# Sixteen places instead of fifteen for the experts' weights, six of them under an earlier event, and the next place from a queue

### What is the reference?

```
N_EXPERTS, TOP_K, D_MODEL, D_EXPERT = 32, 2, 1024, 256
x = x + gate_mix * hybrid_mixer(u)            # merge of the two branches, then w_out
u = modulate(rmsnorm(x, norm_ffn_g))
# router: one group of four, two experts of its eight, weights per token
# each expert: silu(u @ w_gate) * (u @ w_up), then @ w_down
x = x + gate_ffn * sum over the chosen experts of weight * expert(u)
return rmsnorm(x, final_norm_g)
```

### What was edited?

There are 16 places. Six in `BIG` may be filled once the mLSTM's output is done ("mlstm out", 3) and one once the second branch projection is done, where all seven waited for the last addition of the second mixer to the residual. The new place is columns 256 to 511 of each row block of the residual tile `X`; it is written in runs of 256 floats and used for the 32 main experts alone. Places are handed out from a queue: a load takes the first place in it that suits it, and puts the place back at the end with its own last use as the event.

```diff
-UNITS = 15
+UNITS = 16
...
-        for i in range(3):
-            places += [(wr[last[i]][:, UNIT * h:UNIT * h + UNIT], ("slot free", loads[i - 4])) for h in range(2)]
-        places += [(BIG[:, o:o + UNIT], ("x", "mix2", 7)) for o in (0, 2048, 4096, 6144, 12288, 14336, 16384)]
+        places += [(BIG[:, o:o + UNIT], ("mlstm out", 3)) for o in (0, 2048, 4096, 6144, 12288, 14336)]
+        places += [(wr[last[0]][:, UNIT * h:UNIT * h + UNIT], ("slot free", loads[-4])) for h in range(2)]
+        places.append((BIG[:, 16384:16384 + UNIT], ("branch proj", 1, 7)))
+        places.append((X[:, :, 256:512], ("merged 2", 7)))
+        places += [(wr[last[i]][:, UNIT * h:UNIT * h + UNIT], ("slot free", loads[i - 4])) for i in (1, 2) for h in range(2)]
         places.append((wr[last[3]][:, 0:UNIT], ("slot free", loads[-1])))
...
-        place_of = {load: m % UNITS for m, load in enumerate(eloads)}
-        def place_free(e, m):
-            e.wait_ge(*at(*(places[m][1] if m < UNITS else ("slot free", eloads[m - UNITS]))))
+        in_x = 10
+        place_of, free_with = {}, {}
+        free = [(m, place[1]) for m, place in enumerate(places)]
+        for load in eloads:
+            m = next(i for i, (x, event) in enumerate(free) if load[1] < MAIN or x != in_x)
+            place_of[load], free_with[load] = free.pop(m)
+            free.append((place_of[load], ("slot free", load)))
...
-                place_free(e, m)
+                e.wait_ge(*at(*free_with[load]))
+                m = place_of[load]
...
+                if m == in_x:
+                    src = src.rearrange("p (a b) -> p a b", b=256)
...
-                                     up_weights(n, h)[:, k % 4, :], start=k == 0, stop=k == 7, skip_group_check=True)
+                                     up_weights(n, h, k % 4), start=k == 0, stop=k == 7, skip_group_check=True)
```

More of the change, by code:

```diff
@@ new lines, in up_weights, with down_weights @@
+        def up_weights(n, h, k):
+            t = places[place_of["eup", n, h]][0]
+            if place_of["eup", n, h] == in_x:
+                return t[:, 2 * k:2 * k + 2, :]
+            return t.rearrange("p (k f) -> p k f", k=4)[:, k, :]
+        def down_weights(n, q, h):
+            t = places[place_of["edn", n, 0]][0]
+            if place_of["edn", n, 0] == in_x:
+                return t[:, 4 * q + 2 * h:4 * q + 2 * h + 2, :]
+            return t.rearrange("p (q d) -> p q d", q=2)[:, q, 512 * h:512 * h + 512]
@@ L2873, in sp_expert_loads @@
         def sp_expert_loads(e):
-            for m, load in enumerate(eloads):
+            for load in eloads:
                 kind, n, h = load
@@ L2877, in sp_expert_loads @@
                     continue
-                place_free(e, m)
+                e.wait_ge(*at(*free_with[load]))
+                m = place_of[load]
                 src = eup_d[128 * n:128 * n + 128, UNIT * h:UNIT * h + UNIT] if kind == "eup" else edn_d[128 * n:128 * n + 128, :]
-                e.dma_start(places[m % UNITS][0], src).then_inc(*unit_full[m % UNITS].inc("loaded", load, by=16))
+                if m == in_x:
+                    src = src.rearrange("p (a b) -> p a b", b=256)
+                e.dma_start(places[m][0], src).then_inc(*unit_full[m].inc("loaded", load, by=16))
         def pool_expert_loads(e):
             e.wait_ge(*at("extra experts"))
-            for m, load in enumerate(eloads):
+            for load in eloads:
                 kind, n, h = load
@@ L2887, in pool_expert_loads @@
                     continue
-                place_free(e, m)
+                e.wait_ge(*at(*free_with[load]))
                 src = eup_d.rearrange("r (h w) -> (r h) w", h=2) if kind == "eup" else edn_d
                 o = (16 * h if kind == "eup" else 32) + n - MAIN
-                e.indirect_dma_start(places[m % UNITS][0], None, src, bass.IndirectOffsetOnAxis(ap=extra_ids[:, o:o + 1], axis=0),
+                e.indirect_dma_start(places[place_of[load]][0], None, src,
+                                     bass.IndirectOffsetOnAxis(ap=extra_ids[:, o:o + 1], axis=0),
                                      bounds_check=8191 if kind == "eup" else 4095, oob_is_err=False).then_inc(
-                                         *extra_full[m % UNITS].inc("loaded", load, by=16))
+                                         *extra_full[place_of[load]].inc("loaded", load, by=16))
         def step(e, i):
@@ L3149, in pe_down @@
                         o = 32 * x
-                        i = e.matmul(b[o:o + 32, :], actT[p % 2][:, q, o:o + 32], down_weights(n)[:, q, 512 * h:512 * h + 512],
+                        i = e.matmul(b[o:o + 32, :], actT[p % 2][:, q, o:o + 32], down_weights(n, q, h),
                                      start=q == 0, stop=q == 1, skip_group_check=True)
```

### What does the profiler show before the change?

One profiled execution on the slowest core, in us unless ns is written; L12 is line 12 of the kernel. 1 busy time (PEld: TensorE's weight loads), 2 busy tenths in 40 slices (PEclk: granted clock), 3 DMA queues, 4 the chain that ended last, 5 costly groups with the idle time before them and its releaser, 6 DMA issues.

```text
span 2886.7 us, 35286 instructions
## 1 busy us (share of the span) xinstructions
PE 2709.9 (94%) x14450; PEld 2161.8 (75%) x14450; DVE 1535.5 (53%) x2715; ACT 967.7 (34%) x1723; POOL 57.6 (2%) x59
## 2 busy tenths in 40 slices
PE   6999999999999999999999999999999999986776
PEld 3888887876667888878888788798997777772333
DVE  3777754366225877647776353635555844542112
ACT  3322224256114322233222243635444424321111
POOL 0000000000000000000000000000000000000130
PEclk7999999999999999999999999999999899988898
DMA  7345442200223445334476322053524121169876
GB/s 297 150 179 194 182 171 88 81 22 30 83 78 117 161 168 217 141 135 166 173 278 254 130 88 103 31 189 143 201 81 194 63 84 65 54 256 386 346 304 247
DMA packets 48863, 456.54 MB, mean 158 GB/s; under 512 B 10688, under 2 KB 12096, under 8 KB 12608
## 3 DMA queue, kind: packets, MB, share of 16 engines
q1 hardware_dynamic: 41504, 446.01, 40.2%
q0 software_dynamic: 6912, 6.32, 0.6%
q10 hardware_dynamic: 288, 1.97, 0.2%
HBM read 497.25 MB, written 1.05 MB: 173 GB/s over the span
## 4 chain that ended last, share of the span: by engine, by line
PE 86%; DMA 5%; DVE 4%; ACT 3%; issue 1%; SPq 0%; DVEq 0%; ACTq 0%
PE ps L497 59%; PE ps L1220 3%; PE ps L2172 3%; PE ps L3124 2%; PE ps L1561 2%; DMA wr<-eup 2%; DMA BIG<-eup 1%; PE ps L1212 1%; PE ps L1140 1%; DMA BIG<-edn 1%; PE ps L1117 1%; PE ps L502 1%; PE ps L2779 1%; PE ps L2231 1%; PE nb L1162 1%
## 5 line engine op out<-in xcount | busy, mean ns | idle before, releaser
L497 PE MATMUL ps<-UL,fh 128*128 128x512 f32 (+1 forms) x1408 | 517.2, 367 | 22.5 <-DVE UL L751 21.6
L497 PE MATMUL ps<-UH,fl 128*128 128x512 f32 (+1 forms) x1408 | 515.4, 366 | 0.0
L497 PE MATMUL ps<-UH,fh 128*128 128x512 f32 (+1 forms) x1408 | 514.7, 366 | 0.0
L491 DVE TENSOR_TENSOR fl<-wr,fh 128x1024 fp32r<-128x1024 f32 (+1 forms) x304 | 328.5, 1081 | 245.8 <-ACT fh L484 245.6
L484 ACT CAST fh<-wr 128x1024 fp32r<-128x1024 f32 (+1 forms) x304 | 282.2, 932 | 199.4 <-PE ps L497 181.7
L497 PEld LDWEIGHTS ps<-UL,fh 128*128 128x128 f32 x1408 | 268.6, 191 | 68.7 <-DVE UL L751 21.3
L543 DVE SCALAR_TENSOR_TENSOR acc<-wr,CA 128x1024 f32<-128x1024 f32 x256 | 312.4, 1220 | 3.7
L497 PEld LDWEIGHTS ps<-UH,fh 128*128 128x128 f32 x1408 | 269.3, 191 | 42.0
L497 PEld LDWEIGHTS ps<-UH,fl 128*128 128x128 f32 x1408 | 269.2, 191 | 41.4
L497 PE MATMUL ps<-HH,fh 128*128 128x512 f32 (+1 forms) x704 | 255.2, 363 | 0.0
L497 PE MATMUL ps<-HL,fh 128*128 128x512 f32 (+1 forms) x704 | 255.2, 362 | 0.0
(11 more groups left out here) (492 smaller groups left out, 4079.7 us busy)
## 6 DMA issues: line engine op xcount, KB each, us to landing
wr<-ws SPq DMA_DIRECT2D x130, 2048.0 KB, 7.9
wr<-ws SPq DMA_DIRECT2D x32, 1408.0 KB, 6.0
wr<-eup SPq DMA_DIRECT2D x33, 1024.0 KB, 16.2
BIG<-eup SPq DMA_DIRECT2D x31, 1024.0 KB, 15.1
wr<-edn SPq DMA_DIRECT2D x16, 1024.0 KB, 8.2
BIG<-edn SPq DMA_DIRECT2D x16, 1024.0 KB, 14.0
wr<-ws SPq DMA_DIRECT2D x8, 1536.0 KB, 6.3
wr<-ws SPq DMA_DIRECT2D x9, 1024.0 KB, 5.0
```

What stands on the lines that cost most here:

```text
L491: e.tensor_tensor(lv, raw_tile(sp.units[n]), hv.bitcast(F32), ALU.subtract).then_inc(*low_done.inc("low", event))
L497: i = e.matmul(out, l, r, start=first and n == 0, stop=last and n == len(pairs) - 1, skip_group_check=True)
```

### How long did it take before?

| | before |
|---|---|
| median of 3 runs | 2888.83 us (2887.61 to 2891.28) |
| the profiled execution | 2888.54 us |
| its span | 2886.7 us |
| PE busy | 2709.9 us (94%) |
| DVE busy | 1535.5 us (53%) |
| ACT busy | 967.7 us (34%) |
| SyncE queue's waits for expert places freed by the up matmuls, from 2480 us on | 159.4 us in 19 waits |

### What was predicted before the run?

The supply of expert weights by DMA was taken to bound the kernel where the change acts. Terms: 2.6 + 4 x 2.6 = 13 us at most, about 1 us left out for clock and overlap; forecast 2877 us, range 2871 to 2884.

### Faster or slower?

The kernel needs nearly the same time, 0.26% less.

The changed kernel takes 2880.77 us (median of 15 runs, 2874.71 to 2882.76) against 2887.84 us (median of 15, 2883.0 to 2892.08) for the kernel before: ratio 0.9974, 95% interval 0.9967 to 0.9981, about 7 us faster. The profiled execution has a span of 2876.9 us, 9.8 us less than the one before. Of these, 2.07 us are already there when quad F0's up starts (2598.91 us before, 2596.84 after), and 2.0 us of them at 2526 us, ahead of anything the change touches. So stages are compared from F0's start on; the last addition to the residual begins 270.12 us after it before and 262.33 us after it now: 7.8 us.

A forecast was written before the change was run, and what follows sets the result against it.

The forecast's parts named there:

- The early fill brings nothing: Before quad F0: filling six places some 40 us earlier brings little by itself, as all 15 places are full either way.
- Each pair of a beyond and a first quad gains one load: From 2700 us on, F4 to F7: first down load issued before up ends, one load fewer behind the release, 4 x 2.6 us.
- The first fill gains one load: At F0's start, which waits for the router: one load more on board when the stream goes on, 2.6 us.
- Runs of 256 floats in X are harmless: Loads to X: the output's 1 MB in such runs lands in 4.8 us against 5.0 us for a contiguous load.
- the rival of the forecast: 1 KB runs under full load halve the rate; six later X loads cost 16 us against 12 gained, 2893 us; slower 0.05.

### Why was the prediction right, and where its sum was off?

The forecast was 2877 us, in a range of 2871 to 2884; the kernel takes 2880.77 us, 7.1 us less than before, where 12 were forecast. The range held this because it reached down to a gain of 5 us, not because every term came out. The main cause of the gain is that one more load can be on board. With all sixteen places, but those that the change fills earlier filled only after the last addition of the mixer to the residual, the kernel took 2878.61 us (ratio 0.9966, interval 0.9952 to 0.9979); with the early fill but without the place in X, so with fifteen, it took 2888.84 us (1.0002, interval 0.9993 to 1.0011); with the early fill and fourteen places it took 2904.52 us (1.0049, interval 1.0035 to 1.0063). Ratios are to the kernel before. A fourth run had the sixteen places of the change but wrote the X loads in runs of 2048 floats, not 256: 2879.99 us (0.9971, interval 0.9959 to 0.9983).

In what follows F0 to F7 are the first quads of experts, which hold all 32, and B0 to B3 the beyond quads, which take the tokens that overflow. They run in the order F0 F1 F2 F3 B0 F4 B1 F5 B2 F6 B3 F7. Up is the matmuls with the gate and up weights, in two halves, and down those with the down weights.

Point by point:

- *The early fill brings nothing, since all places are full before quad F0 starts.* Right, and shown by the first two of these runs. The fifteen places are full either way, and the stream goes on only when F0's up returns its first places.
- *Each pair of a beyond and a first quad gains one load, 2.6 us, four times.* The mechanism was right. From the start of one first quad's second up half to the next, over the three intervals from F4 to F7, the mean (of one profiled execution each) was 43.5 us with fourteen places, 41.1 (before) and 42.1 us (early fill alone) with fifteen, and 38.9, 39.6 and 39.1 us in the three kernels with sixteen. One place is 2.4 us between the means of fifteen and sixteen (41.6 and 39.2). The change's own trace against the one before: 6.6 us in the three intervals where 7.8 were forecast, and 1.8 us from B0's up to F4's second half, where 2.6 were. From the end of one such half to the start of the next, without the half itself, the three intervals became shorter by 2.1, 2.2 and 2.4 us; the rest is the length of the halves (5.68, 5.33 and 5.27 us before, 5.16, 6.11 and 5.05 after). The trace shows the forecast way of it: the first down load of F4 is issued at 2711.24 us, ahead of the end of its up at 2726.14, into the gap that stood there before.
- *The first fill gains one load, 2.6 us.* This term was mis-sized: at the start of B0's up, 95.13 us after F0's start before and 94.55 after, it had brought 0.6 us. The load for which TensorE waits there landed 1.1 us earlier than before, and 2.2 us earlier (89.53 to 87.29) with the X place written as one run: the short runs took 1.1 us of the term. Another 0.5 us went between that landing and B0's up, 5.60 us before and 6.13 after. The 0.4 us that are left of the 2.6 stay open.
- *Runs of 256 floats in X are harmless.* This step failed. It was read from two latencies: the one store of the output, 4.8 us from issue to landing, and the median of nine contiguous loads, 5.0 us. The store goes out of the chip's memory and not into it, and nothing else was in the queue. In a full queue such a load moves at 331 GB/s, against 415 in long runs; the kernel before already showed a lower rate in the store, 347 GB/s once it moves (the row below). In the whole time the loss can't be told from none: 2879.99 us without short runs, 2880.77 with. Of the eight X loads (seven behind the first, where the forecast counted six) only three (issued at 2610.43, 2645.58 and 2692.29 us) stand in a full stream; one goes out before F0 and four ahead of the end of an up, into gaps. That a halved rate would make the kernel slower, the rival of the forecast, did not come: the rate falls by a fifth, not by half.

The DMA queues during the output's store in the kernel before, from 2870 to 2887 us in 40 equal slices of 0.425 us:

```profile
GB/s 0 0 0 0 0 0 0 0 0 0 0 0 0 0 0 0 0 0 0 0 0 0 0 0 0 0 0 0 0 0 270 347 347 347 347 347 349 113 0 0
```

The Trainium skill, "DMA: Bandwidth & Descriptors", section "Why small descriptors are slow (HBM only)", gives a fixed cost of about 3 cycles for each packet on top of one for each 32 bytes. Worked out from that page, an estimate for 1 KB runs is 35 cycles for 32, a rate lower by 9%; this case's trace shows 20% (331 against 415 GB/s), so the measurement decides, and the direction agrees.

The terms as measured in the traces: 0.6 us to B0, 1.8 to F4's second half, 6.6 to F7's, and 1.2 us lost again behind it, together 7.8 us where the sum said 13 and the forecast 12. The last loss is in TensorE's clock. F7's second up half, 32 matmul records, took 5.34 us before and 6.55 after. The stretches of that half, before and after (bounds, PE, PEld, DVE, ACT and POOL busy, granted clock, DMA share, GB/s):

```profile
2848.73:2854.07 5.34, 5.34 (x33) 1.63 (x34) 0.00 (x0) 0.00 (x0) 0.00 (x0) 0.68 1.01 422
```

```profile
2837.65:2844.20 6.55, 6.55 (x33) 1.65 (x34) 0.00 (x0) 0.00 (x0) 0.00 (x0) 0.55 1.05 415
```

The same half takes 3.47 us in a stretch at full clock (B1's, 2735.07 to 2738.54 us). Behind these waits for weights TensorE runs partly at its lower level, 1.2 of 2.4 GHz (granted clock 0.68 and 0.55 in the two rows), and how much of the work falls there differs from wait to wait: F7's half took 4.99 to 6.55 us in the six kernels, 5.34 to 5.88 with fifteen places and 4.99 to 6.55 with sixteen. So this 1.2 us may be a matter of single executions; it is not shown to come from the change. The 0.5 us ahead of B0 is lost to the clock too, but in the same measure in several kernels. The stretch of F2's down, before, after and with X in one run:

```profile
2688.80:2694.04 5.24, 5.24 (x36) 1.54 (x40) 0.69 (x1) 0.59 (x1) 0.00 (x0) 0.69 0.99 413
```

```profile
2685.61:2691.39 5.78, 5.78 (x36) 1.70 (x40) 0.69 (x1) 0.59 (x1) 0.00 (x0) 0.62 1.01 422
```

```profile
2686.82:2693.18 6.36, 6.36 (x36) 1.85 (x40) 0.69 (x1) 0.59 (x1) 0.00 (x0) 0.57 1.02 424
```

In these three the earlier the weights land, the lower the clock that the same matmuls get, and the kernel with X in one run loses 1.1 us to it of the 2.2 that its load had gained on the kernel before. Two further kernels repeat it: 5.24 us at 0.69 with fifteen places filled early, where the load landed 89.51 us after F0's start, and 5.78 us at 0.62 with sixteen filled late, where it landed after 88.45. With fourteen places it landed after 92.03 us and the same stretch took 5.34 us at 0.68, so the landing is not all that counts. What sets the clock there was not tried.

How much of the gain belongs to the new place as such, and how much to its being kept for the main experts, was not separated either. The step from fourteen to fifteen places, where nothing is kept for anyone, gave 1.5 to 2.4 us for each interval. This suggests that most of the gain needs no such rule, but no run shows it.

### What carries over to other kernels?

Ask of a prefetch whether all its places are already full when the consumer starts: then filling it earlier is worth nothing, and one place more is worth up to one load at each point where the stream has to wait for a release. Count those points, and price them with the load's time at the rate of a full queue; here that was 2.6 us for each, and 0.6 to 2.6 us came. Measure the cost of short runs in a full queue too; here the latency of a single transfer did not show it.

### What did the runs show of the hardware that was not expected?

A 1 MB load written in runs of 1 KB moved at 331 GB/s in a full queue, against 415 GB/s in runs of 8 KB, while a lone 1 MB store out of 1 KB runs landed 4.8 us after its issue, no later than contiguous loads of that size (median 5.0 us), though it moved at 347 GB/s. And transfers that landed earlier did not bring the matmuls that wait for them forward by as much: 36 matmul records took 5.24, 5.78 and 6.36 us at a granted clock of 0.69, 0.62 and 0.57 as their weights landed 89.53, 88.42 and 87.29 us after F0's start.
